# Query norm sums by a constant head selector instead of one-column products

### Which function is being tuned?

```python
q = (rms_norm(c_q, g_qa) @ w_q_up).reshape(B, S, MLA_HEADS, MLA_QK)   # 16 x (128 + 64)
...
q = rms_norm(q, g_qn)            # x * rsqrt(mean(x*x over 192) + 1e-6) * gain
k = rms_norm(k, g_kn)
```

### Which lines change?

The stationary operand becomes a 128-column slice of a constant: all zero but for one column of ones, whose place in the slice is the head's number (for a pair, two columns with ones on one half of the rows each). The squares are streamed, 192 columns at once, and all 24 products accumulate in bank 6 into a tile with heads on partitions. The rotary key moves to bank 7 and its own sums from chunk 5 to chunk 9. One VectorE operation scales the sums, two TensorE transposes within the key projection bring query positions back onto partitions, and VectorE copies them to `rq`; ScalarE's copy of the pairs' sums and VectorE's addition go. The second layer is not touched.

```diff
             def query_sums(i):
                 pe.wait_ge(s_qsq, i + 1)
-                for t in range(2):
-                    if pair_of(i) is not None:
-                        at = 32 * t + A_HEADS + 2 * pair_of(i)
-                        dst, rhs = bank[7][0:HT, at:at + 2], half
-                    else:
-                        at = 32 * t + head_of(i)
-                        dst, rhs = bank[7][0:HT, at:at + 1], ones[:, 0:1]
-                    mm = nc.tensor.matmul(dst, q_sq[:, i % Q_RING, t * HT:(t + 1) * HT], rhs, start=True, stop=True)
-                mm.then_inc(s_qs, 1)
+                if pair_of(i) is not None:
+                    at = C_PAIR + A_HEADS - 2 * pair_of(i)
+                else:
+                    at = C_HEAD + A_HEADS - head_of(i)
+                nc.tensor.matmul(bank[6][:, 0:WIN], cst[:, at:at + P], q_sq[:, i % Q_RING, :], start=i == 0,
+                                 stop=i == Q_CHUNKS - 1).then_inc(s_qs, 1)
...
-                if i == 5:
+                if i == 9:
                     pe.wait_ge(s_krsq, 1)
+                    pe.wait_ge(s_krtok, 1)
...
-            act.wait_ge(s_qs, Q_CHUNKS)
-            copy(qsum[0:HT, :, :], bank[7][0:HT, 0:64].rearrange("p (t h) -> p t h", t=2)[:, :, A_HEADS:2 * A_HEADS]
-                 ).then_inc(s_qsc, 1)
...
-            dve.wait_ge(s_qsc, 1)
-            link(nc.vector.tensor_tensor(
-                rq[0:HT, :, :], bank[7][0:HT, 0:64].rearrange("p (t h) -> p t h", t=2)[:, :, 0:A_HEADS],
-                qsum[0:HT, :, :], ALU.add))
-            link(nc.vector.tensor_scalar(kr_mean[:, :], bank[7][:, 64:64 + TT], 1.0 / QK, EPS, ALU.mult, ALU.add))
-            nc.vector.tensor_scalar(rq[0:HT, :, :], rq[0:HT, :, :], 1.0 / QK, EPS, ALU.mult,
-                                    ALU.add).then_inc(s_rqm, 1)
+            dve.wait_ge(s_krsum, 1)
+            nc.vector.tensor_scalar(kr_mean[:, :], bank[7][:, 0:TT], 1.0 / QK, EPS, ALU.mult, ALU.add)
+            dve.wait_ge(s_qs, Q_CHUNKS)
+            nc.vector.tensor_scalar(qsum[0:A_HEADS, :], bank[6][0:A_HEADS, 0:WIN], 1.0 / QK, EPS, ALU.mult,
+                                    ALU.add).then_inc(s_qsc, 1)
             splits(end_head(-1) - 1)
+            dve.wait_ge(s_rqt, 1)
+            nc.vector.tensor_copy(rq[0:HT, :, :], bank[6][0:HT, 0:2 * A_HEADS].rearrange("p (t h) -> p t h", t=2)
+                                  ).then_inc(s_rqm, 1)
             keys(0)
...
                     elif t == 1:
-                        pe.wait_ge(s_rqm, 1)
+                        pe.wait_ge(s_qsc, 1)
+                        for e in range(2):
+                            mm = nc.tensor.transpose(bank[6][0:HT, e * A_HEADS:(e + 1) * A_HEADS],
+                                                     qsum[0:A_HEADS, e * HT:(e + 1) * HT], ident[0:A_HEADS, 0:A_HEADS])
+                        mm.then_inc(s_rqt, 1)
...
+    c[:, C_HEAD + A_HEADS] = 1.0
+    c[p, C_PAIR + A_HEADS + p // ROPE] = 1.0
```

More of the change, by code:

```diff
@@ L72 @@
 ARENA = 207 * 1024
-C_IDENT, C_PERM, C_ONES, C_COS, C_SIN, C_STACK, C_HALF, C_INV, C_END = 0, 128, 256, 384, 512, 640, 704, 706, 708
+C_IDENT, C_PERM, C_ONES, C_COS, C_SIN, C_STACK, C_INV, C_HEAD, C_PAIR, C_END = (
+    0, 128, 256, 384, 512, 640, 704, 706, 850, 994)
 G_A, G_KV, G_B, G_QA, G_KVA, G_QN, G_KN, G_QR, G_KR, G_SINK, G_BK, G_BQ, G_END = (
@@ L188, in trunk @@
             ("mask_b", [P, WIN], BF16), ("gains", [P, G_END], F32), ("qgain", [P, 2], F32),
-            ("nsink", [P, PAIRS_B], F32), ("rq", [P, 2, A_HEADS], F32), ("qsum", [P, 2, A_HEADS], F32),
+            ("nsink", [P, PAIRS_B], F32), ("rq", [P, 2, A_HEADS], F32), ("qsum", [P, WIN], F32),
             ("mx", [P, 4], F32), ("nmx", [P, 4], F32), ("minus_half", [P, B_HEADS], F32),
@@ L198, in trunk @@
         ident, perm, ones = (cst[:, c:c + P] for c in (C_IDENT, C_PERM, C_ONES))
-        stack, half = cst[:, C_STACK:C_HALF], cst[:, C_HALF:C_HALF + 2]
+        stack = cst[:, C_STACK:C_INV]
         xk_hi, xk_lo, at_x1 = place(at_x, ("xk_hi", [P, KD, S], F32R), ("xk_lo", [P, KD, S], F32R))
@@ L290, in trunk @@
             "s_krg", "s_krp", "s_krrot", "s_krt", "s_krtok", "s_krsq", "s_krsum"))
-        s_qsq, s_qg, s_qp, s_rot, s_qrh, s_qrl, s_qh, s_ql, s_qs, s_qsc, s_rqm, s_rqn = (sem(n) for n in (
-            "s_qsq", "s_qg", "s_qp", "s_rot", "s_qrh", "s_qrl", "s_qh", "s_ql", "s_qs", "s_qsc", "s_rqm", "s_rqn"))
+        s_qsq, s_qg, s_qp, s_rot, s_qrh, s_qrl, s_qh, s_ql, s_qs, s_qsc, s_rqt, s_rqm, s_rqn = (sem(n) for n in (
+            "s_qsq", "s_qg", "s_qp", "s_rot", "s_qrh", "s_qrl", "s_qh", "s_ql", "s_qs", "s_qsc", "s_rqt", "s_rqm", "s_rqn"))
         s_k, s_kc, s_kss, s_kmean, s_rk, s_ksc, s_ktr, s_kh, s_kd = (sem(n) for n in (
@@ L798, in _ @@
                     act.wait_ge(s_krt, 1)
-                    copy(kr_tok[:, :, :], bank[6][:, :].rearrange("p (t d) -> p t d", t=TT)).then_inc(s_krtok, 1)
+                    copy(kr_tok[:, :, :], bank[7][:, :].rearrange("p (t d) -> p t d", t=TT)).then_inc(s_krtok, 1)
                 if i >= 4 and i % 3 == 1:
@@ L1167, in rotary_keys @@
                 dve.wait_ge(s_krp, 1)
-                link(nc.vector.tensor_tensor(kr_raw[:, :], bank[6][:, :], sin_t[:, 0:S], ALU.mult))
+                link(nc.vector.tensor_tensor(kr_raw[:, :], bank[7][:, :], sin_t[:, 0:S], ALU.mult))
                 nc.vector.tensor_tensor(krg[:, :], kr_t1[:, :], kr_raw[:, :], ALU.add).then_inc(s_krrot, 1)
@@ L1661, in _ @@
                     pe.wait_ge(s_krg, 1)
-                    nc.tensor.matmul(bank[6][:, :], perm, krg[:, :], start=True, stop=True).then_inc(s_krp, 1)
+                    nc.tensor.matmul(bank[7][:, :], perm, krg[:, :], start=True, stop=True).then_inc(s_krp, 1)
                 if i == 4:
@@ L1666, in _ @@
                     for t in range(TT):
-                        mm = nc.tensor.transpose(bank[6][:, t * P:(t + 1) * P], krg[:, t * P:(t + 1) * P], ident)
+                        mm = nc.tensor.transpose(bank[7][:, t * P:(t + 1) * P], krg[:, t * P:(t + 1) * P], ident)
                     mm.then_inc(s_krt, 1)
@@ L1670, in _ @@
                     spread(3, bank[5], P, TT)
-                if i == 5:
+                if i == 9:
                     pe.wait_ge(s_krsq, 1)
+                    pe.wait_ge(s_krtok, 1)
                     for t in range(TT):
-                        mm = nc.tensor.matmul(bank[7][:, 64 + t:65 + t], kr_sq[0:ROPE, t * P:(t + 1) * P],
+                        mm = nc.tensor.matmul(bank[7][:, t:t + 1], kr_sq[0:ROPE, t * P:(t + 1) * P],
                                               ones[0:ROPE, 0:1], start=True, stop=True)
@@ L2040, in constants @@
     c[p, C_STACK + p % OWN] = 1.0
-    c[p, C_HALF + p // ROPE] = 1.0
+    c[:, C_HEAD + A_HEADS] = 1.0
+    c[p, C_PAIR + A_HEADS + p // ROPE] = 1.0
     c[:, C_COS:C_SIN] = p[:, None] % FREQS == p[None, :] % FREQS
```

### What does the profiler show before the change?

The page is one execution under the profiler, slowest core; times in us unless marked ns, Lnnn a source line. Parts: engine busy times, 40 slices in busy tenths (PEclk is TensorE's granted clock), DMA queues, the critical chain, the costliest instruction groups (busy, mean ns, idle before and its releaser), DMA issues.

```text
span 715.7 us, 9216 instructions; the slowest of 8 cores (704.4 to 715.7 us)
## 1 busy us (share of the span) xinstructions
PE 652.3 (91%) x3526; PEld 502.4 (70%) x3526; DVE 386.4 (54%) x612; ACT 303.4 (42%) x563; POOL 244.8 (34%) x208
## 2 busy tenths in 40 slices
PE   0799978899998999788998998988999999999997
PEld 0799878788887997566876877788997333345532
DVE  5677785737168762448559468553663032563012
ACT  5267467622246543345355354444663021333010
POOL 6159972515064526307226054013443010100000
PEclk9999989999988559999999999999999999999999
DMA  6878758523223222110120210669779998999995
GB/s 182 238 246 240 240 182 245 172 92 114 89 88 92 88 86 60 59 32 29 36 82 1 60 59 1 218 199 318 229 213 296 358 296 258 311 340 323 333 333 209
DMA packets 35212, 126.04 MB, mean 176 GB/s; under 512 B 3936, under 2 KB 4192, under 8 KB 35168
## 3 DMA queue, kind: packets, MB, share of 16 engines
q1 hardware_dynamic: 35168, 125.45, 54.9%
HBM read 124.91 MB, written 0.52 MB: 175 GB/s over the span
## 4 chain that ended last, share of the span: by engine, by line
PE 67%; DVE 13%; POOL 6%; ACT 5%; issue 4%; DMA 4%; SPq 0%; DVEq 0%; POOLq 0%; ACTq 0%
PE bank L1548 13%; PE bank L1867 11%; PE bank L1570 7%; PE bank L1572 7%; PE bank L1571 7%; PE bank L1552 6%; PE bank L1852 4%; DVE low_a L1041 3%; PE bank L1856 2%; DVE mx L1262 2%; PE bank L1913 2%; DVE xq L1042 2%; POOL red L538 1%; DMA raw_a<-in_wo 1%; ACT high_a L679 1%
## 5 line engine op out<-in xcount | busy, mean ns | idle before, releaser
L1041 DVE TENSOR_TENSOR low_a<-raw_a,high_a 128x1024 fp32r<-128x1024 f32 x100 | 148.6, 1505 | 45.0 <-ACT high_a L679 44.6
L679 ACT ACTIVATE high_a<-raw_a 128x1024 fp32r<-128x1024 f32 x110 | 114.2, 1054 | 48.4 <-DMA raw_a<-in_wo 26.2
L1548 PE MATMUL bank<-xq,high_a 128*128 128x384 f32 x320 | 98.3, 375 | 31.1 <-DVE low_a L1041 29.8
L1548 PEld LDWEIGHTS bank<-xq,high_a 128*128 128x128 f32 x320 | 62.4, 197 | 32.8 <-DVE low_a L1041 22.4
L1552 PE MATMUL bank<-xq,low_a 128*128 128x192 f32 x320 | 79.7, 259 | 0.0
L1548 PE MATMUL bank<-qn,high_a 128*128 128x384 f32 x256 | 75.9, 366 | 2.1 <-POOL low_a L602 2.1
L1552 PEld LDWEIGHTS bank<-xq,low_a 128*128 128x128 f32 x320 | 63.7, 200 | 0.0
L1552 PE MATMUL bank<-qn,low_a 128*128 128x192 f32 x256 | 62.8, 255 | 1.0 <-DVE qn L1041 1.0
L1570 PE MATMUL bank<-high_a,c_hi 128*128 128x512 f32 x128 | 52.2, 408 | 3.5 <-DVE kr_l L1041 2.2
L1572 PE MATMUL bank<-high_a,c_lo 128*128 128x512 f32 x128 | 51.2, 400 | 0.0
L1571 PE MATMUL bank<-low_a,c_hi 128*128 128x512 f32 x128 | 50.9, 398 | 0.0
(11 more groups left out here) (276 smaller groups left out, 1337.2 us busy)
## 6 DMA issues: line engine op xcount, KB each, us to landing
raw_c<-in_bin SPq DMA_DIRECT2D x34, 512.0 KB, 8.3
raw_a<-in_gate SPq DMA_DIRECT2D x32, 512.0 KB, 5.0
raw_a<-in_wo SPq DMA_DIRECT2D x32, 512.0 KB, 4.9
raw_b<-in_bin SPq DMA_DIRECT2D x30, 512.0 KB, 10.0
raw_c<-in_wob SPq DMA_DIRECT2D x20, 512.0 KB, 15.0
raw_a<-in_qup SPq DMA_DIRECT2D x12, 512.0 KB, 3.5
raw_b<-in_wob SPq DMA_DIRECT2D x12, 512.0 KB, 17.7
raw_a<-in_ckv SPq DMA_DIRECT2D x10, 512.0 KB, 4.3
```

Of the source, the lines that this page charges most:

```text
L679: return nc.scalar.activation(dst, src, ACT.Copy)
L1041: return nc.vector.tensor_tensor(dst, src, high.bitcast(F32), ALU.subtract)
L1548: return nc.tensor.matmul(dst[:, 0:2 * WIN], w_hi[:, cols], acts[:, k, :], start=first, stop=last)
```

### How long did it take before?

| | |
|---|---|
| time, median of 3 runs (lowest to highest) | 718.89 us (717.7 to 723.11) |
| the profiled execution's own time | 717.49 us |
| its span, the slowest of 8 cores | 715.7 us |
| spans of cores 0 to 7 | 708.9, 707.1, 709.0, 704.4, 707.7, 715.6, 715.7, 708.6 us |
| mean granted clock of cores 0 to 7 | 0.968, 0.969, 0.958, 0.971, 0.959, 0.955, 0.951, 0.960 |
| busy in the span: TensorE, weight loads, VectorE, ScalarE, GpSimd | 91%, 70%, 54%, 42%, 34% |

### What was predicted before the run?

It took the half clock in the first layer's query up-projection to hold back the two slowest cores: 7 us gained less about 1 us of extra work, the other cores (at most 709.0 us) then setting the end; 712.5 us, range 706 to 719.

### Did it help?

New time over old: 0.9941, so faster.

| | before | after |
|---|---|---|
| time, median of 21 runs each | 718.89 us | 715.72 us |
| ratio after to before (95% interval) | | 0.9941 (0.9918 to 0.9964) |
| span of the 8 cores, mean over runs (14 of the kernel before, from beside the experiments, and 16 of the changed one) | 710.6 us | 708.4 us |
| span of the slowest core, mean over the same runs | 716.6 us | 713.4 us |
| granted clock of the 8 cores over the whole span, mean over the same runs (lowest to highest run) | 0.959 (0.956 to 0.963) | 0.973 (0.968 to 0.976) |

A forecast was written before the change was run, and what follows sets the result against it.

The forecast's parts named there:

- the clock would recover earlier: First layer's query up-projection: the granted clock, at 0.50 for 36 us, would return earlier; worth up to 14 us.
- streams in place of weight loads keep the array working: Query sums: streams of 192 columns replace weight loads behind one column, the reason given for an earlier clock recovery.
- took half, 7 us, for this limit: Query up-projection: vector and scalar work then limits, so 7 of up to 14 us gained on the two slowest cores.
- the sums cost up to 2 us more: Query sums: 0.1 us more in each of 24 chunks if all ran at half clock, at most 2 us.
- Under 1 us for the transposes and the copy: Near 266 us: the two transposes and the later copy add under 1 us.
- the two slowest cores would gain their 6 us: Two slowest cores: 7 us from the clock less about 1 us of extra work; others, at most 709.0 us, set the end.

### Why was the prediction right, and where its size was off?

The main cause of the 0.6% is TensorE's clock in the query up-projection of the first layer, not the work that the sums need. In the middle of this stage TensorE waits for ScalarE, 2.2 to 3.6 us before the change and 2.0 to 3.0 us after, and during such a wait, or within some 2 us of its end, the clock fell to its lower level, 1.2 GHz. With the one-column products it then stayed there for 17 to 41 us on six of eight cores; with the 192-column streams it was back within 3 to 7 us on all eight. At half clock TensorE needed 3.0 us for a chunk; with the clock up the other engines set the pace, 2.3 us for a chunk (56 us for 24, the stage with no sums at all). So the stage fell from 61.3 to 57.5 us as the mean of eight cores, and from 64 us on the three cores that had been down longest to the 57 to 59 us that all cores take now.

What shows the clock as the cause: one 192-column product added to each chunk, with the old products left in place, gave TensorE more to do and yet shortened the stage to 58.3 us. Doubling the one-column products shortened the waits for ScalarE just as much, to at most 1.9 us, but the clock fell on all eight cores, stayed at half for 24 to 44 us on five of them, and these took 67 to 72 us; with the added stream it was down for at most 14 us, and on three cores not before the last 2 us. Leaving the sums out gave 56.1 us, hardly less than the new sums. And it is not one lucky execution: over whole runs the granted clock was 0.968 to 0.976 after the change and 0.973 to 0.978 with the stream added, against 0.956 to 0.963 before.

Point by point:

- That the clock would recover earlier and that this would pay, with other engines then limiting: right. Its reason, that streams in place of weight loads keep the array working, is borne out in part: the clock also returned with the loads kept and a stream added (14 us at most), and with neither loads nor streams for the sums (3 to 7 us). The forecast priced 36 us at half clock at up to 14 us, from the matmuls that two cores passed in 12 us (52 and 86), and took half, 7 us, for this limit. The three cores that had been down longest took 64.2 us as their mean, 6.7 us more than the mean of all now. The half came from no row, so that it fits so well is partly luck; by chunks, 36 us hold 12 of them at 3.0 us, and 0.7 us less for each makes some 8 us.
- That the sums cost up to 2 us more: wrong in sign, and small. From start to next matmul they took 0.39 us at half clock where the old ones took 0.54. The price had been taken from a rotary swap (0.63 us) that stood right before the sums. At full clock such a swap takes 0.32 us before sums of either form (216.72 to 217.04 us on core 6 before, 243.05 to 243.37 on core 0 after) but 0.19 us before a matmul of the projection (207.24 to 207.43 on core 6 after), as long as the new sums, which have such a matmul behind them. It didn't matter, as doubling the new products cost the stage 0.1 us.
- Under 1 us for the transposes and the copy: right; the part from the key projection to the first maximum grew by 0.6 us.
- That the two slowest cores would gain their 6 us and the others, at most 709.0 us long, would then set the end, 712.5 us: this step set the size too high. It took the other cores' spans in one execution. But the core that ends last changes from run to run: the stage begins between 194 and 203 us on different cores, and from the attention's last exponential to the end it takes 247 to 251 us on most, 259 on two cores of the execution profiled after the change. Averaged over runs, the cores gained 2.2 us and the slowest core 3.3 us (716.6 to 713.4); the ratio gives 4.2 us where 6.4 were forecast.

The Trainium skill, "TensorE: Matmul & The Clock Gate", Part 1: The HAM clock gate, says that the array stands at the low clock by default and that activity releases it. The traces agree that a fall to 1.2 GHz came with a wait for ScalarE and that the clock returned under work (after 3 to 7 us in the changed kernel). But they also show TensorE recorded as busy for 12.00 of 12.00 us in three windows in a row at 0.50 (228 to 264 us on two cores before), so the busy time in a profile does not tell the clock.

What stays open is why some cores came back with one-column products (two of eight within 10 us, and three of eight with twice as many) and others did not, and why a wait of 1.3 us was followed by a fall on some cores and not on others. The runs show how often, not what decides it. Nor is it shown which engine sets the pace at full clock; VectorE, busy for 10 to 11 of 12 us, is the likely one.

### What carries over to other kernels?

When an engine is busy throughout and yet slow, read the granted clock beside its busy time, on every core and stage by stage, before counting its instructions. If it lies at half while the same code runs faster on another core, look for products that load weights to stream a column or two, and put the long operand on the streaming side, even if the arithmetic grows; what the stage can gain is bounded by the next engine, here probably VectorE, and what the kernel gains by how far the cores differ for other reasons.

### What was not expected of the hardware?

- TensorE can show no idle time for about 40 us and still be granted half its clock: 52 matmuls in 12 us at 0.50 before, against 86 at 0.98 on another core of the same execution.
- The same wait of 1.3 us was followed by 14 us at half clock with a 192-column product added to each chunk and by 44 us with the one-column products doubled instead, on one core each.
- More work made a stage no longer or even shorter: the stage took 57.6 us with each 192-column product done twice against 57.5 us with it done once, and its clock was 0.97 to 1.00 instead of 0.85 to 0.95; the old kernel with such a product added took 58.3 us against 61.3.
- Four records for one or two columns, with their loads of 96 columns of squares, took longer to the next matmul than two records that stream 192 columns: 0.54 against 0.39 us at half clock, 0.28 against 0.19 us at full.
